# Products of constants put into five waits of TensorE in a two-layer hybrid attention and expert trunk

## What was changed

A helper that issues `n` products of the bf16 identity (128x128) with three constant bf16 masks (384 columns) into a bank of PSUM that is overwritten later is called at five places in the layer. TensorE's program also waits once for `par_ready`, which DVE signals after it has written the masks.

```diff
+            def keep_running(b, n):
+
+                for _ in range(n):
+                    pe.matmul(bank[b][:, 0:3 * P], ident_b, mask_mats[:, :], start=True, stop=True)
+
             pe.wait_ge(const_loaded, 16)
+            pe.wait_ge(par_ready, 1)
             with pe.Fori(0, DEPTH) as l:
                 for t in range(NT):
                     pe.wait_ge(nat_ready, l * 2 * NT + t + 1)
                     transposes(l, "h", t)
+                keep_running(1, 24)
                 pe.wait_ge(x_split, (l + 1) * NT)
...
                 pe.wait_ge(logf_ready, l + 1)
                 b = begin(l, "F")
+                keep_running(b, 4)
                 for q in range(NT):
...
                         for n in range(3):
                             fox_scores(l, h, n)
+                        if h == 0:
+                            keep_running(4, 30)
                         for i in range(NT):
                             sb_sum(l, h, i)
+                keep_running(1, 24)
                 pe.wait_ge(out_split, (l + 1) * 8)
...
+                keep_running(1, 60)
                 pe.wait_ge(assigned, l + 1)
                 b = begin(l, "pos")
```

## What the kernel has to compute

```python
for l in range(DEPTH):                                   # DEPTH = 2
    h = rmsnorm(x, norm_mix[l])
    proj = h @ w_in[l]                                   # 1024 -> 3461 columns
    # 6 retention heads, 5 stick-breaking heads, 5 forgetting heads, 64 wide
    F = cumsum(log_f)                                    # forget gates
    between = reverse_cumsum(log_1m) - log_1m            # stick-breaking sums
    ...
    x = x + merged @ w_out[l]
    h = rmsnorm(x, norm_ffn[l])
    # top-1 of 4 groups, then top-2 of its 8 experts, 32 experts in all;
    # the position of a token in its expert's buffer comes from counts of assignments
    ...
    x = x + segment_sum(gate * (silu(xb @ w_gate[e]) * (xb @ w_up[e])) @ w_down[e])
return rmsnorm(x, norm_final)
```

## Baseline

| what | value |
|---|---|
| median of three runs | 1895.91 us (1888.88 to 1903.75) |
| the profiled execution: span | 1895.0 us |
| TensorE busy (PE) | 1682.8 us, 89% |
| DVE busy | 760.8 us, 40% |
| ACT busy | 426.7 us, 23% |
| mean granted TensorE clock | 0.934 |
| PE waited for DVE before L1010, both layers | 16.8 us |
| PE waited for DVE before L1152, both layers | 13.1 us |
| PE waited for DVE before L916 (`ring_r`), both layers | 13.6 us |
| PE waited for DVE before L958 (`trn_r`), both layers | 10.5 us |

### Its profile

The page is one execution under the profiler, slowest core; times in us unless marked ns, Lnnn a source line. Parts: engine busy times, 40 slices in busy tenths (PEclk is TensorE's granted clock), DMA queues, the critical chain, the costliest instruction groups (busy, mean ns, idle before and its releaser), DMA issues.

```text
span 1895.0 us, 26671 instructions
## 1 busy us (share of the span) xinstructions
PE 1682.8 (89%) x10176; PEld 1080.7 (57%) x10176; DVE 760.8 (40%) x1405; ACT 426.7 (23%) x882; POOL 75.4 (4%) x53
## 2 busy tenths in 40 slices
PE   4999889869999999999469998889599999999991
PEld 3878867654444544455257786668454445444550
DVE  3422666443333333333344246763433333333334
ACT  4222346420001000100142233554100111001101
POOL 0000140000000000000100004100000000000001
PEclk8989969879999999999779998889799999999996
DMA  7602300166999999999353013010699999999964
GB/s 257 152 29 73 134 1 1 45 266 264 422 423 422 423 423 422 423 423 374 111 181 104 31 56 123 1 45 2 268 391 425 422 422 423 422 423 422 422 247 151
DMA packets 100326, 477.03 MB, mean 252 GB/s; under 512 B 11360, under 2 KB 31968, under 8 KB 51104
## 3 DMA queue, kind: packets, MB, share of 16 engines
q1 hardware_dynamic: 86736, 447.01, 58.3%
q10 hardware_dynamic: 10240, 16.79, 2.5%
q0 software_dynamic: 3280, 12.32, 2.4%
HBM read 453.29 MB, written 22.81 MB: 251 GB/s over the span
## 4 chain that ended last, share of the span: by engine, by line
PE 85%; DVE 5%; ACT 4%; issue 3%; DMA 1%; SPq 0%; POOL 0%; ACTq 0%; POOLq 0%; DVEq 0%
PE bank L1043 23%; PE bank L916 21%; PE bank L1065 12%; PE bank L1022 12%; PE bank L972 4%; PE bank L958 3%; PE bank L1030 3%; ACT work L682 2%; PE bank L1010 2%; PE bank L985 1%; DVE work L1206 1%; PE bank L1142 1%; PE bank L909 1%; PE bank L996 1%; DMA trn<-ybuf,dest 1%
## 5 line engine op out<-in xcount | busy, mean ns | idle before, releaser
L1043 PE MATMUL bank<-ring,work 128*64 128x256 f32 x3456 | 383.9, 379 | 1.9 <-DVE work L1206 1.9
L1043 PEld LDWEIGHTS bank<-ring,work 128*64 128x64 f32 x3456 | 247.7, 137 | 145.0 <-issue 26.3
L1022 PE MATMUL bank<-nat,work 128*64 128x512 f32 x1024 | 234.8, 601 | 14.8 <-DVE work L1206 14.8
L916 PE MATMUL bank<-ring_r,trn_r 128*128 128x384 f32 (+3 forms) x768 | 205.2, 351 | 6.4 <-DVE v_log_r L1206 4.0
L916 PE MATMUL bank<-trn_r,ring_r 128*128 128x512 f32 x512 | 175.8, 417 | 13.6 <-DVE ring_r L1206 13.6
L916 PE MATMUL bank<-ring_r 128*128 128x512 f32 (+3 forms) x512 | 186.4, 364 | 0.0
L1508 DVE TENSOR_SCALAR work<-work 128x256 f32<-128x256 f32 x64 | 18.8, 294 | 350.3 <-ACT work L687 350.3
L1022 PEld LDWEIGHTS bank<-nat,work 128*64 128x64 f32 x1024 | 74.2, 139 | 136.9 <-issue 112.9
L916 PEld LDWEIGHTS bank<-ring_r,trn_r 128*128 128x128 f32 x768 | 138.5, 190 | 18.8 <-issue 8.5
L682 ACT ACTIVATE work<-bank 128x512 f32<-128x512 f32 x64 | 38.2, 597 | 431.1 <-PE bank L1022 431.1
L1206 DVE TENSOR_TENSOR ring_r<-ring,ring_r 128x1024 fp32r<-128x1024 f32 (+3 forms) x64 | 66.5, 1056 | 155.8 <-ACT ring_r L662 155.5
(11 more groups left out here) (168 smaller groups left out, 1857.6 us busy)
## 6 DMA issues: line engine op xcount, KB each, us to landing
ring<-w_up SPq DMA_DIRECT2D x64, 2048.0 KB, 15.3
ring<-w_gate SPq DMA_DIRECT2D x44, 2048.0 KB, 13.1
region_qk<-w_down SPq DMA_DIRECT2D x22, 2048.0 KB, 11.8
ring<-w_down SPq DMA_DIRECT2D x22, 2048.0 KB, 12.3
v_log<-w_gate SPq DMA_DIRECT2D x20, 2048.0 KB, 13.5
trn<-w_down SPq DMA_DIRECT2D x20, 2048.0 KB, 12.3
ybuf<-work ACTq DMA_DIRECT2D x128, 128.0 KB, 6.8
ring<-w_out SPq DMA_DIRECT2D x4, 2048.0 KB, 8.0
```

What stands on the lines that cost most here:

```text
L916: ins = pe.matmul(dst, lhs, rhs, start=start and n == 0, stop=stop and n == 2)
L1022: ins = pe.matmul(bank[2][half * CAP:(half + 1) * CAP, :], hot[:, 0, t, :], nat[:, t, half * 512:(half + 1) * 512], start=t == 0, stop=t = ...
L1043: ins = pe.matmul(dst[half * CAP:(half + 1) * CAP, 0:256], xt[:, j * P + h * CAP:j * P + (h + 1) * CAP], w[:, h, j, half * 256:(half + 1) ...
```

## Measured

Slower: a run takes 0.64% more time than it did.

The changed kernel takes 1906.65 us (median, 1900.0 to 1911.63) and the kernel before, timed beside it, 1892.8 us (1888.26 to 1904.46). The ratio is 1.0064, with a 95% interval of 1.0052 to 1.0076: slower by 0.6%, some 12 us by the ratio and 13.9 us between the medians, where 1883 us were predicted. The profiled execution of the changed kernel has a span of 1898.4 us and is near the fast end of its runs, the one of before has 1895.0 us, so the two traces show only 3.4 us of the loss.

What follows compares the result with a forecast made beforehand. DVE or ACT bounds these places, so gain comes only from TensorE's clock: 2.8 - 0.3 - 0.8 + 6 + 2.5 - 5.4 = 4.8 us a layer, 9.6 over both, 13 with warm first scores; 1883 us, range 1868 to 1900.

Steps and rivals of the forecast that it cites:

- The 60 products run past their wait: Before the position products: 12.4 us from a cold start against 6.55 us of wait, 5.4 us lost on the path per layer.
- "Nothing comes back" behind the 60: Behind the position products: the 7.38 us wait cools the clock again, so the 60 products' cost brings no gain.
- The gains of the other places: Four places besides the 60, per layer: 2.8 gained, 0.3 and 0.8 lost, 6 and 2.5 gained.
- The 30 products ahead of the first stick-breaking sums: Start cold, end near 7.6 us against a 6.83 us wait: 0.8 lost; the TensorE-bound stretch behind gains about 6.
- The clock was taken to hold once it had risen: Before the projection, 24 products should carry the high clock to it; behind the 30, the stretch at 0.50 gains about 6 us.
- The two times 24 products, ahead of the projection and of the output transposes: 4 us each inside waits of 7 and 5.31 us; 2.8 us gained at the projection, 2.5 at output transposes and products.
- The four products ahead of the forget gates' sums: Before the F products: 0.6 us of filler, mostly hidden behind DVE; 0.3 us lost.
- a way to the other side: Clock rises late or falls again before the profiting work; 60 run cold 19 us, 30 for 9.6; ends near 1912 us.

## Afterwards

### Why the prediction was wrong

The prediction was 1883 us, a gain of 10 to 13 us; the kernel lost 12 to 14. The main cause of the loss is the 60 products ahead of the position products. With them alone, and nothing at the other four places, the kernel took 1907.11 us (ratio 1.0082 to the kernel before); with the other four places and without them 1891.86 us (1.000); with 20 products at that place alone, which end inside the wait, 1892.85 us (0.9992). The sign was lost elsewhere: the gains that were to outweigh this loss stayed away, because the clock did not hold once it was up.

- **The 60 products run past their wait: right in mechanism.** The prediction took 12.4 us for the products against a wait of 6.55 us, and a loss of 5.4 us a layer (the two numbers would make 5.85). The trace has 12.08 us for the products, TensorE 5.2 us late at the position products, and 4.7 us lost on the path, where DVE idles 4.73 us for them. A cold product took what was assumed: 20 products, nearly all of them cold, ran 6.16 us, and 24 warm ones 4.07 us. The Trainium skill, page "TensorE: Matmul & The Clock Gate", section "Wait — 56ns, not 53.3ns?", puts the distance of two product starts at columns over 1.2 GHz cold and at columns over 2.4 GHz plus 2.5 ns warm; an estimate from that page for 384 columns is 320 and 162.5 ns, and the trace agrees.
- **"Nothing comes back" behind the 60 left out a cost.** The prediction had the clock merely cool again in the next wait. In the changed kernel the clock also fell a second time 9 us into the expert phase, and the first 20 us of that phase had 8.8 us of low clock against 5.0 before; the experts took 1.9 us longer in the first layer and 2.6 us in the second. With the 60 alone they took 0.9 and 2.8 us longer, and the second fall was there in the second layer only. With the direct delay that makes 4.7 x 2 + 1.9 + 2.6 = 13.9 us for this place, where 10.8 were forecast, and taking it out gave 1906.65 - 1891.86 = 14.8 us. With the 20 products alone the first layer's experts took 528.20 us, as before (528.34).
- **The gains of the other places: this is where the sign was lost.** The prediction summed 2.8 - 0.3 - 0.8 + 6 + 2.5 = 10.2 us a layer for them, 20 us in all; the four places together measured nothing (1.000, 0.9977 to 1.0022). Had only the 60 been mis-sized, by 3 us, the kernel would still have been faster.
- **The 30 products ahead of the first stick-breaking sums, 6 us a layer: read from one layer.** In the first layer of the kernel before, the heads from the second sum of the first stick-breaking head on took 339.39 - 255.25 = 84.1 us, and 329.06 - 250.95 = 78.1 us in the changed kernel, with the clock at 1.00: the 6 us are real there. In the second layer of before they took 1272.53 - 1192.67 = 79.9 us, since the clock had risen sooner, so only 1.8 us were to be had; the prediction doubled the first layer. The 0.8 us that the products themselves were to cost did not appear: the first sum started 19.0 us after the first scores in the first layer and 19.8 us in the second, with them and without.
- **The clock was taken to hold once it had risen.** In the changed kernel's second layer it fell three times inside the heads: once at a wait of 2.3 us for DVE, and twice in windows with TensorE busy 10.00 of 10.00 us and 8.00 of 8.00. That stage took 108.8 us. Over the eight traces, the clock rose 15 to 17 us after the first scores of the heads in the six layers with the 30 products, and 25 to 36 us after them in the ten without; it fell again inside the heads in five of the six and in three of the ten. So the earlier rise was mostly paid back: the heads took 98.8 to 108.8 us with the 30 (mean of six layers 103.5) and 102.6 to 107.9 us without (mean of ten 104.4). The 30 alone gave 1894.21 us (1.0023, 0.9996 to 1.005), and the changed kernel without them 1906.05 us against 1906.65 with them.
- **The two times 24 products, ahead of the projection and of the output transposes: right in sign, less than half in size.** Predicted were 2.8 and 2.5 us a layer. Where the clock held, that is what came: 68.45 us of projection against 71.30, and 62.0 us of output part against 64.5. But it held in one of eight layers at the projection and in three of eight at the output part. In the other seven it fell in the 3.3 us left between the products and the projection, or within 2 us behind it. The means are 70.0 us of projection with the products (eight layers) and 70.9 without, 63.3 us of output part and 64.3: 1 us each. With these two places alone the clock was 0.70 and 0.50 in the first 6 us of the projection, and the kernel took 1890.64 us against 1893.78 (0.9978, 0.9958 to 0.9999), 3 to 4 us of the 10.6 forecast.
- **The four products ahead of the forget gates' sums, 0.3 us lost.** No run takes them alone; they are part of the four places that measured nothing together.

The prediction did name a way to the other side, the clock falling again before the work that should profit, with 1912 us. The falls came and the time was 1906.65 us, but the 60 and the 30 products did not run cold for 19 and 9.6 us as it had them: they took 12.08 and 7.35 us.

The Trainium skill's page "TensorE: Matmul & The Clock Gate" has, in its section "What's actually happening", that the monitor behind the clock runs on its own, not from the start of a kernel, and that one kernel shows 6, 11 or 14 cold products in different runs. The traces agree that the moment of the rise varies between two passes of the same instructions: in the kernel before, the heads stayed cold for 33 us from their first scores in one layer (granted clock 0.66 from 264 to 270 us) and for 27 us in the other (0.65 from 1193 to 1198 us).

The spread between executions of one kernel is the clock as well. Each run lists its span and its mean granted clock, and 2 x span x (1 - clock) is an estimate of its time at the lower level. It gives 190 us for the shortest execution of the changed kernel (1898.2 us) and 214 us for the longest (1909.7 us): half of the 24 us between them is 12 us, and the spans differ by 11.5. The profiled execution lies 6 us below the median of its runs by the same measure (190 us against some 200).

Open: what decides whether the clock falls in the heads or early in the expert phase. That it depends on how the stage lies against the monitor would fit the falls at different heads in different traces, but no run placed the stage on purpose.

### What to carry to other kernels

Filler products are work like any other: price them at the clock at which they start, and let them end inside the wait; 20 of them, started cold, fitted 6.56 us and cost nothing that could be measured, 60 cost 14 us in two layers. Do not count on the clock holding to the real work: after 24 warm products and 3.3 us of idle time it fell at or near the start of the work in seven of eight layers. And take a clock gain from several layers and timed runs, not from one stage of one trace: here one layer promised 6 us and the mean over sixteen gave about 1.

### What the runs showed of the hardware that was not expected

The granted clock fell to the lower level (1.2 GHz) while TensorE was busy by the records without a gap, and stayed there for 3 to 10 us: 0.57 in a window of 8.00 us with 8.00 us busy, and 0.57 in one of 12.00 us with 12.00 us busy (250 to 262 us in the kernel with the four other places and without the 60). What ran at the falls in the heads were float32 scores with 64 rows, products with 64 columns and their sums; the same instructions ran at 1.00 for 58 us in another trace (one score pair 2.03 us against 1.12). From the first scores of the heads in the kernel before, such work ran 11.4 us without a gap at 0.50, and after a wait 14.4 us more (13.87 busy) still at 0.50. Where the 30 or the 60 products of bf16 with 128 rows and 384 columns ran at that level in the changed kernel, the clock rose 4 to 5 us after the first of them. Which feature of the work makes the difference, no run tests.
